# A DeepNorm layer norm whose last step is split between ScalarE and POOL

## The chip, the cores and the metric

The kernel runs on one core of a Trainium2 chip. The metric is the device time of one execution in microseconds (us), lower is better. The engines named below are TensorE (PE, with its weight loads as PEld), VectorE (DVE), ScalarE (ACT), GpSimd (POOL) and SyncE (SP). Each works through its own list of instructions in order and waits for others by semaphores. PSUM is where the matmuls write, SBUF is the working memory, and DMAs move data between SBUF and the chip's main memory.

## The reference, cut to what matters

One layer of a decoder is computed for 1024 prompt tokens and 32 sample tokens, each of width 1024: adaLN modulation, a gated mixer beside sparse attention, a first post-norm, a mixture of experts, a second post-norm. The change touches only the second norm:

```
def layer_norm(x, g, b):
    xf = x.astype(jnp.float32)
    mu = jnp.mean(xf, axis=-1, keepdims=True)
    var = jnp.mean(jnp.square(xf - mu), axis=-1, keepdims=True)
    y = (xf - mu) * lax.rsqrt(var + LN_EPS)
    return (y * g.astype(jnp.float32) + b.astype(jnp.float32)).astype(x.dtype)

    f = hier_moe(h.reshape(B * T, D), w_group_router, w_expert_router, w_gate, w_up, w_down).reshape(B, T, D)
    x = layer_norm(DEEPNORM_ALPHA * x + gate2 * f, ln2_g, ln2_b)
```

hier_moe gives each token the weighted sum of the results of its two experts.

## The kernel before, in words

The program is a row of stages, each closed by a barrier of all engines. The longest by far is the expert stage, in which the weights of 32 experts stream in; it writes the experts' rows to the memory tensor ys_dram. The last stage, the combine stage, is the one changed. It works on nine tiles of tokens, numbered t = 0 to 8: eight of 128 rows, and the last of 32 rows (the sample tokens). x1, the layer's input to this norm, lies in the SBUF tensor mixT (x_s for the last tile).

For each tile the engines do the following, with the line numbers of the kernel before:

- POOL issues two indirect DMAs (L2142), which gather the two experts' rows of each token from ys_dram into y1 and y2. Each has four buffers. The first four tiles are gathered at the start, and tile t+4 in POOL's step t, once the matmul of tile t has freed the buffer.
- PE adds the two, weighted, into PSUM by matmuls against diagonal matrices (L2166), eight matmul records a tile.
- DVE multiplies PSUM by the gate into fx (L2198, called **gate** below), and adds ALPHA times x1 in place (L2208, **residual**).
- ACT computes the sum (L2177), the negative mean (L2179) and the sum of squared deviations (L2183) of the row: together **the statistics**.
- POOL makes the reciprocal deviation of it, with two instructions on one column: times 1/D plus EPS (L2152), to the power of minus a half (L2154).
- DVE, two tiles later in its own list, subtracts the mean and multiplies by the vector ln2_g, in place (L2202, **centre**), and at last multiplies by the reciprocal deviation and adds the vector ln2_b into yo (L2214, **last step**).
- SP sends yo to the output by a DMA (L2129), four buffers deep.

The order on every engine is that of the Python loops; no scheduler moves anything. In DVE's step t stand: gate of t, centre of t-2, residual of t, last step of t-2. In POOL's step t: the two gathers of tile t+4, then the two small instructions of tile t. The small columns nmean and rstd rotate through three buffers.

Of the kernel before, what the change touches and what calls it, by code (L numbers as in the profile page):

```python
# [9 lines left out]
ALU = mybir.AluOpType  # L10
ACT = mybir.ActivationFunctionType
AX = mybir.AxisListType.X

P = 128
# [41 lines left out]
def rows(t):  # L56
    return P if t < TILES else NS
# [50 lines left out]
def step_kernel(nc, a, outs):  # L108
# [20 lines left out]
    with ExitStack() as keep, ExitStack() as tail:  # L129
        def sb(ctx, name, shape, dt=F32):  # L130
            return ctx.enter_context(nc.sbuf_tensor(name, shape, dt))

        def sem(ctx, name):
            return ctx.enter_context(nc.semaphore(name))
# [5 lines left out]
        def c(name, r=P):  # L140
            n, w = at[name]
            return const[0:r, n:n + w]
# [13 lines left out]
        bias = sb(tail, "bias", [P, bias_at[TILES - 1]])  # L156
# [1143 lines left out]
        TA = TILES + 1  # L1300
        with ExitStack() as ctx:
# [38 lines left out]
            def wide(y):  # L1340
                return y.rearrange("p (c n) -> p c n", n=P)

            def x1_of(t, r, b):
                return mixT[:, :, t * P:(t + 1) * P] if t < TILES else wide(z[0:r, b, :])
# [750 lines left out]
        with ExitStack() as ctx:  # L2095
            y1 = sb(ctx, "y1", [P, 4, D])
            y2 = sb(ctx, "y2", [P, 4, D])
            fx = sb(ctx, "fx", [P, 2, D])
            dev = sb(ctx, "dev", [P, 2, D])
            yo = sb(ctx, "yo", [P, 4, D])  # L2100
            nmean = sb(ctx, "nmean", [P, 3, 1])

            def wide(y):
                return y.rearrange("p (c n) -> p c n", n=P)

            def x1_of(t):
                return mixT[:, :, t * P:(t + 1) * P] if t < TILES else wide(x1_s[:, :])
            rstd = sb(ctx, "rstd", [P, 3, 1])
            y_tile = [outs[0][0, t * P:(t + 1) * P, :] for t in range(TILES)] + [outs[1].rearrange("b t d -> (b t) d")]
            g_y = [sem(ctx, f"g_y{i}") for i in range(4)]  # L2110
            g_f = sem(ctx, "g_f")
            g_gated = sem(ctx, "g_gated")
            g_res = sem(ctx, "g_res")
            g_sum = sem(ctx, "g_sum")
            g_mean = sem(ctx, "g_mean")
            g_sq = sem(ctx, "g_sq")
            g_eps = sem(ctx, "g_eps")
            g_rs = sem(ctx, "g_rs")
            g_ctr = sem(ctx, "g_ctr")
            g_out = sem(ctx, "g_out")  # L2120
            g_st = [sem(ctx, f"g_st{i}") for i in range(4)]

            with nc.Block() as block:  # L2123
                @block.sync
                def _(sp):
                    for t in range(TA):
                        r = rows(t)
                        sp.wait_ge(g_out, t + 1)
                        sp.dma_start(y_tile[t], yo[0:r, t % 4, :]).then_inc(g_st[t % 4], 16)  # L2129
                    for i in range(4):  # L2130
                        sp.wait_ge(g_st[i], 16 * len(range(i, TA, 4)))

                @block.gpsimd
                def _(pool):
                    g = nc.gpsimd

                    def gather(t):
                        r = rows(t)
                        if t >= 4:
                            pool.wait_ge(g_f, t - 3)  # L2140
                        for k, y in enumerate((y1, y2)):
                            g.indirect_dma_start(out=y[0:r, t % 4, :], out_offset=None, in_=ys_dram[:, :],  # L2142
                                                 in_offset=bass.IndirectOffsetOnAxis(ap=slot[0:r, k, t:t + 1].bitcast(U32), axis=0)).then_inc(g_y[t % 4], 16)

                    for t in range(4):
                        gather(t)
                    for t in range(TA):
                        r, m = rows(t), rstd[0:rows(t), t % 3, :]
                        if t + 4 < TA:
                            gather(t + 4)  # L2150
                        pool.wait_ge(g_sq, t + 1)
                        g.tensor_scalar(m, m, 1.0 / D, EPS, ALU.mult, ALU.add).then_inc(g_eps, 1)  # L2152
                        pool.wait_ge(g_eps, t + 1)
                        g.tensor_tensor(m, m, c("minushalf", r)[:, 0:1], ALU.pow).then_inc(g_rs, 1)  # L2154

                @block.tensor
                def _(pe):
                    pe.wait_ge(g_diag, 2 * TA)
                    for t in range(TA):
                        r = rows(t)  # L2160
                        pe.wait_ge(g_y[t % 4], 32 * (t // 4 + 1))
                        if t >= 4:
                            pe.wait_ge(g_gated, t - 3)
                        for k, y in enumerate((y1, y2)):
                            for half in range(2):
                                last = nc.tensor.matmul(bank[2 * (t % 4) + half][0:r, :], diag[0:r, k, t, 0:r], y[0:r, t % 4, half * 512:(half + 1) * 512],  # L2166
                                                        start=(k == 0), stop=(k == 1))
                        last.then_inc(g_f, 1)

                @block.scalar  # L2170
                def _(act):
                    for t in range(TA):
                        r, x, m = rows(t), x1_of(t), nmean[0:rows(t), t % 3, :]
                        act.wait_ge(g_res, t + 1)
                        if t >= 3:
                            act.wait_ge(g_out, t - 2)
                        nc.scalar.activation(wide(dev[0:r, 0, :]), x, ACT.Copy, accum_out=m).then_inc(g_sum, 1)  # L2177
                        act.wait_ge(g_sum, t + 1)
                        nc.scalar.activation(m, m, ACT.Copy, scale=-1.0 / D).then_inc(g_mean, 1)  # L2179
                        act.wait_ge(g_mean, t + 1)  # L2180
                        if t >= 1:
                            act.wait_ge(g_sq, t)
                        nc.scalar.activation(wide(dev[0:r, 1, :]), x, ACT.Square, bias=m, accum_out=rstd[0:r, t % 3, :]).then_inc(g_sq, 1)  # L2183

                @block.vector
                def _(dve):
                    v = nc.vector
                    dve.wait_ge(g_v, 32)
                    for t in range(TA + 2):
                        if t < TA:  # L2190
                            r, x = rows(t), x1_of(t)
                            dve.wait_ge(g_f, t + 1)
                            if t == TILES:
                                dve.wait_ge(g_gv, 16 * SEQS)
                            gate = vec2["gate2"] if t < TILES else gate2_s
                            if t >= 2:
                                dve.wait_ge(g_res, t - 1)
                            v.tensor_tensor(fx[0:r, t % 2, :], psum[0:r, 1024 * (t % 4):1024 * (t % 4) + 1024], gate[0:r, :], ALU.mult).then_inc(g_gated, 1)  # L2198
                        if t >= 2:
                            r2, x2 = rows(t - 2), x1_of(t - 2)  # L2200
                            dve.wait_ge(g_sq, t - 1)
                            v.scalar_tensor_tensor(out=x2, in0=x2, scalar=nmean[0:r2, (t - 2) % 3, :], in1=wide(vec2["ln2_g"][0:r2, :]),  # L2202
                                                   op0=ALU.add, op1=ALU.mult).then_inc(g_ctr, 1)
                        if t < TA:
                            dve.wait_ge(g_gated, t + 1)
                            if t == TILES:
                                dve.wait_ge(g_x, 16)
                            v.scalar_tensor_tensor(out=x, in0=x, scalar=ALPHA, in1=wide(fx[0:r, t % 2, :]), op0=ALU.mult, op1=ALU.add).then_inc(g_res, 1)  # L2208
                        if t >= 2:
                            dve.wait_ge(g_ctr, t - 1)  # L2210
                            dve.wait_ge(g_rs, t - 1)
                            if t >= 6:
                                dve.wait_ge(g_st[(t - 2) % 4], 16 * ((t - 2) // 4))  # L2213
                            v.scalar_tensor_tensor(out=wide(yo[0:r2, (t - 2) % 4, :]), in0=x2, scalar=rstd[0:r2, (t - 2) % 3, :], in1=wide(vec2["ln2_b"][0:r2, :]),  # L2214
                                                   op0=ALU.mult, op1=ALU.add).then_inc(g_out, 1)


_INS = ['x_prompt', 'x_sample', 'cache_k', 'cache_v', 'cache_kidx', 'page_table', 'c_prompt', 'c_sample',
# [21 lines left out]
```

## Time and profile before

| what | value |
| --- | --- |
| median of 3 runs | 1548.54 us |
| the three runs | 1543.58, 1548.54, 1548.98 us |
| the profiled execution, its own time | 1544.46 us |
| its span, first to last instruction | 1542.2 us |
| combine stage in it, first gather to the end | 1479.9 to 1542.2 us |
| busy shares of the whole span: PE, DVE, ACT, POOL | 91%, 37%, 24%, 21% |

The shares are averages over stages with different limits. The combine stage is about 62 us at the end of the program, so a reader should look at that stretch alone: what each engine does from 1479.9 us on, what it waits for, and which piece of work ended last.

### The profile page before, as it was taken

What the parts mean: (1) busy time and instruction counts of PE and PEld (TensorE: products, weight loads), DVE (VectorE), ACT (ScalarE), POOL (GpSimd) and SP (SyncE); (2) the same over time, 40 slices, a digit from 0 to 9 for tenths busy, and PEclk for the clock granted to TensorE, in tenths of its full rate; (3) what the DMA queues carried; (4) which work ended last, traced back from release to release, by engine and by line L of the source; (5) the groups of instructions that cost most, each with busy time, mean ns of one, the idle gap of its engine ahead of it and who ended that gap; (6) DMA issues with size and microseconds to landing.
All of it is one profiled execution on the core that took longest, in us unless ns stands there. A gap on an engine that the chain in (4) does not pass through costs nothing. (4 is left out here: it accounts for less than half of the span.)

```text
span 1542.2 us, 25014 instructions
## 1 busy us (share of the span) xinstructions
PE 1405.9 (91%) x9464; PEld 667.2 (43%) x9464; DVE 572.6 (37%) x1266; ACT 371.7 (24%) x827; POOL 324.3 (21%) x495
## 2 busy tenths in 40 slices
PE   4979999999999899994399999999999999999954
PEld 1644444444566544542244444444444444444421
DVE  1246978993556277436601111111101101010128
ACT  1333544511676411110011111111111111111114
POOL 0217545667000024321000000000000000000046
PEclk8999999999999999996599999999999999999977
DMA  8808222112120434214679999999999999999755
GB/s 325 306 17 277 91 71 85 62 62 71 46 78 17 113 123 159 71 45 155 264 288 387 389 402 405 408 409 405 399 409 406 407 404 398 405 404 395 278 165 185
DMA packets 96365, 377.29 MB, mean 245 GB/s; under 512 B 19567, under 2 KB 37039, under 8 KB 82988
## 3 DMA queue, kind: packets, MB, share of 16 engines
q1 hardware_dynamic: 72924, 319.15, 53.6%
q10 hardware_dynamic: 16384, 32.52, 6.2%
q0 software_dynamic: 6992, 24.78, 5.2%
q8 instruction: 38, 0.62, 0.2%
q14 instruction: 27, 0.22, 0.0%
HBM read 340.59 MB, written 35.81 MB: 244 GB/s over the span
## 5 line engine op out<-in xcount | busy, mean ns | idle before, releaser
L1894 PE MATMUL psum<-wgu,xgT 128*32 128x256 f32 (+1 forms) x3840 | 429.2, 453 | 5.6 <-DMA wgu<-in_w_up_dram 4.7
L1894 PEld LDWEIGHTS psum<-wgu,xgT 128*32 128x32 f32 (+1 forms) x3840 | 170.9, 119 | 261.8 <-issue 212.7
L678 PE MATMUL psum<-w_sb,mixT 128*128 128x512 f32 x512 | 227.0, 596 | 0.0
L1903 PE MATMUL psum<-wd,hidT 128*32 128x256 f32 (+1 forms) x1920 | 220.7, 454 | 0.0
L678 PEld LDWEIGHTS psum<-w_sb,mixT 128*128 128x128 f32 x512 | 94.7, 190 | 120.6 <-issue 107.9
L1943 POOL DMA_INDIRECT xg<-h_dram,tokens x33 | 30.4, 922 | 548.9 <-PE psum L1886 500.4
L1903 PEld LDWEIGHTS psum<-wd,hidT 128*32 128x32 f32 (+1 forms) x1920 | 79.7, 118 | 127.5 <-issue 101.0
L2057 DVE TENSOR_TENSOR hid<-silu,psum 128x256 f32<-128x256 f32 x40 | 16.9, 422 | 281.1 <-ACT silu L2003 281.1
L1453 PE MATMUL psum<-w_o,mixT 128*128 128x512 f32 x256 | 111.6, 594 | 1.1 <-PEq L1165 1.1
L980 DVE TENSOR_SCALAR_CACHE_REDUCE above<-bias,cand 128x384 int8<-128x384 f32 (+3 forms) x128 | 108.3, 846 | 4.6
L2003 ACT ACTIVATE silu<-psum 128x256 f32<-128x256 f32 x40 | 15.3, 383 | 322.6 <-PE psum L1894 322.6
L1453 PEld LDWEIGHTS psum<-w_o,mixT 128*128 128x128 f32 x256 | 48.1, 190 | 60.7 <-issue 60.7
L2078 DVE COPY yy<-psum 128x256 f32<-128x256 f32 x32 | 13.6, 424 | 157.5 <-PE psum L1903 157.5
L2059 DVE TENSOR_TENSOR hid<-silu,psum 128x128 f32<-128x128 f32 x40 | 11.5, 288 | 123.4 <-ACT silu L2005 123.4
L2166 PE MATMUL psum<-y,diag 128*128 128x512 f32 (+1 forms) x72 | 35.1, 646 | 22.0 <-DMA y<-ys_dram,slot 22.0
L1886 PE MATMUL psum<-const,xg 96*128 96x96 f32 x328 | 42.6, 273 | 11.8 <-DMA xg<-h_dram,tokens 11.8
L795 ACT ACTIVATE prob<-prob,nmin 128x128 f32<-128x128 f32 (+7 forms) x64 | 48.7, 766 | 0.0
L1886 PEld LDWEIGHTS psum<-const,xg 96*128 96x128 f32 x328 | 40.0, 205 | 12.0 <-DMA xg<-h_dram,tokens 12.0
L2028 ACT ACTIVATE yy<-psum 128x512 f32<-128x512 f32 x32 | 19.1, 597 | 105.1 <-PE psum L1903 105.1
L633 PE MATMUL psum<-w_idx,mixT 128*128 128x324 f32 (+1 forms) x144 | 44.2, 463 | 0.0
L600 PE MATMUL psum<-const,prob 128*128 128x128 f32 x288 | 41.7, 283 | 1.1 <-ACT qT L916 0.2
L2005 ACT ACTIVATE silu<-psum 128x128 f32<-128x128 f32 x40 | 11.1, 277 | 129.2 <-PE psum L1894 129.2
(375 smaller groups left out, 1609.6 us busy)
## 6 DMA issues: line engine op xcount, KB each, us to landing
wgu<-in_w_gate_dram SPq DMA_DIRECT2D x40, 2048.0 KB, 17.7
wgu<-in_w_up_dram SPq DMA_DIRECT2D x40, 2048.0 KB, 22.5
wd<-in_w_down_dram SPq DMA_DIRECT2D x40, 2048.0 KB, 23.4
ada_b<-in_w_ada_dram ACTq DMA_DIRECT2D x16, 1024.0 KB, 4.9
ys_dram<-yy ACTq DMA_DIRECT2D x80, 128.0 KB, 8.5
ys_dram<-zero SPq DMA_DIRECT2D x22, 384.0 KB, 4.9
ada_a<-in_w_ada_dram SPq DMA_DIRECT2D x4, 2048.0 KB, 15.2
w_sb<-in_w_in_dram SPq DMA_DIRECT2D x4, 2048.0 KB, 10.2
```

What stands on the lines that cost most here:

```text
L600: last = nc.tensor.transpose(bank[BTB[n % 3]][:, col:col + P], src, c("ident"))
L633: last = nc.tensor.matmul(bank[2 + n % 2][0:r, 0:IDX_W], mixT[:, k, t * P:t * P + r], w_idx[:, k, :], start=(k == 0), stop=(k == DC - 1))
L678: last = nc.tensor.matmul(bank[2 + n % 2], mixT[:, k, t * P:(t + 1) * P], w_sb[:, k, n0:n0 + 512], start=(k == 0), stop=(k == DC - 1))
L795: s.activation(x, x, ACT.Exp, bias=nmin[:, e:e + 1], scale=-1.0, accum_out=den[:, e:e + 1]).then_inc(b_exp, 1)
L980: then(v.tensor_scalar(above[:, 0:(t + 1) * P], score_of(t), cand[:, n:n + 1], 0.0, ALU.is_lt, ALU.add, accum_out=under[:, n:n + 1]))
L1453: last = nc.tensor.matmul(out[half], mixT[:, k, t * P:(t + 1) * P], w_o[:, k, half * 512:(half + 1) * 512], start=(k == 0), stop=(k == DC ...
L1886: last = nc.tensor.transpose(bank[1 if k < 4 else 7][:, (k % 4) * CAP:(k % 4 + 1) * CAP], x[:, k, :], c("ident", CAP)[:, 0:CAP])
L1894: last = nc.tensor.matmul(out[m * j:m * j + m, 0:2 * w], xgT[:, b, k, first:first + m], wgu[:, b, :, k, w * j:w * j + w], start=(k == 0), ...
L1903: last = nc.tensor.matmul(out[m * j:m * j + m, 0:w], hT(k), wd[:, b, k, w * j:w * j + w], start=(k == 0), stop=(k == KD - 1))
L1943: nc.gpsimd.indirect_dma_start(out=xg[:, e % 2, :], out_offset=None, in_=h2_dram[:, :], in_offset=bass.IndirectOffsetOnAxis(ap=tokens[0:CA ...
L2028: s.activation(yy1[:, b, :], bank[4], ACT.Copy).then_inc(f_y1, 1)
L2166: last = nc.tensor.matmul(bank[2 * (t % 4) + half][0:r, :], diag[0:r, k, t, 0:r], y[0:r, t % 4, half * 512:(half + 1) * 512], start=(k == ...
```

## The change

The last step, one DVE instruction with two operands of 128x1024 elements (x1 centred, and ln2_b) and a column as scalar, becomes two instructions. ACT multiplies the centred tile by the column rstd and writes yo (an ACTIVATE with Copy and scale, placed behind the statistics of the tile two further on), and POOL adds ln2_b to yo in place (a TENSOR_TENSOR, placed at the end of POOL's step, two tiles later). DVE keeps gate, centre and residual. The output DMA now waits for POOL's addition. The columns nmean and rstd get a fourth buffer, and POOL waits at its start for the loads of ln2_g and ln2_b, as DVE still does.

```diff
-            nmean = sb(ctx, "nmean", [P, 3, 1])
+            nmean = sb(ctx, "nmean", [P, 4, 1])
...
+                    def add(t):
+                        r = rows(t)
+                        pool.wait_ge(g_scale, t + 1)
+                        g.tensor_tensor(yo[0:r, t % 4, :], yo[0:r, t % 4, :], vec2["ln2_b"][0:r, :], ALU.add).then_inc(g_out, 1)
+
+                    pool.wait_ge(g_v, 32)
                     for t in range(4):
                         gather(t)
...
                         pool.wait_ge(g_eps, t + 1)
                         g.tensor_tensor(m, m, c("minushalf", r)[:, 0:1], ALU.pow).then_inc(g_rs, 1)
+                        if t >= 2:
+                            add(t - 2)
+                    for t in (TA - 2, TA - 1):
+                        add(t)
...
+                    def scale(t):
+                        r = rows(t)
+                        act.wait_ge(g_ctr, t + 1)
+                        act.wait_ge(g_rs, t + 1)
+                        if t >= 4:
+                            act.wait_ge(g_st[t % 4], 16 * (t // 4))
+                        nc.scalar.activation(wide(yo[0:r, t % 4, :]), x1_of(t), ACT.Copy, scale=rstd[0:r, t % 4, :]).then_inc(g_scale, 1)
+
                     for t in range(TA):
...
                         act.wait_ge(g_res, t + 1)
-                        if t >= 3:
-                            act.wait_ge(g_out, t - 2)
+                        if t >= 4:
+                            act.wait_ge(g_scale, t - 3)
...
+                        if t >= 2:
+                            scale(t - 2)
+                    for t in (TA - 2, TA - 1):
+                        scale(t)
...
-                        if t >= 2:
-                            dve.wait_ge(g_ctr, t - 1)
-                            dve.wait_ge(g_rs, t - 1)
-                            if t >= 6:
-                                dve.wait_ge(g_st[(t - 2) % 4], 16 * ((t - 2) // 4))
-                            v.scalar_tensor_tensor(out=wide(yo[0:r2, (t - 2) % 4, :]), in0=x2, scalar=rstd[0:r2, (t - 2) % 3, :], in1=wide(vec2["ln2_b"][0:r2, :]),
-                                                   op0=ALU.mult, op1=ALU.add).then_inc(g_out, 1)
```

On POOL, in its steps t = 2 to 4, the order before is this (L2142 a gather, L2152 and L2154 the two small instructions):

```order
L2142 DMA y<-ys_dram,slot 128x1024 x2
L2152 TENSOR_SCALAR rstd<-rstd 128x1
L2154 TENSOR_TENSOR rstd<-rstd,const 128x1
L2142 DMA y<-ys_dram,slot 128x1024 x2
L2152 TENSOR_SCALAR rstd<-rstd 128x1
L2154 TENSOR_TENSOR rstd<-rstd,const 128x1
L2142 DMA y<-ys_dram,slot 32x1024 x2
```

On POOL at the same place the order after is this (the gather is now L2143, the small ones L2159 and L2161, and L2149 is the addition of ln2_b):

```order
L2143 DMA y<-ys_dram,slot 128x1024 x2
L2159 TENSOR_SCALAR rstd<-rstd 128x1
L2161 TENSOR_TENSOR rstd<-rstd,const 128x1
L2149 TENSOR_TENSOR yo<-yo,v2ln_b 128x1024
L2143 DMA y<-ys_dram,slot 128x1024 x2
L2159 TENSOR_SCALAR rstd<-rstd 128x1
L2161 TENSOR_TENSOR rstd<-rstd,const 128x1
L2149 TENSOR_TENSOR yo<-yo,v2ln_b 128x1024
L2143 DMA y<-ys_dram,slot 32x1024 x2
```

One addition now stands ahead of the gathers of tile 7, and two ahead of those of tile 8.

On POOL at the end of its list, from the small instructions of the last tile (32 rows) on, the order after is this:

```order
L2159 TENSOR_SCALAR rstd<-rstd 32x1
L2161 TENSOR_TENSOR rstd<-rstd,const 32x1
L2149 TENSOR_TENSOR yo<-yo,v2ln_b 128x1024 x2
L2149 TENSOR_TENSOR yo<-yo,v2ln_b 32x1024
L2124 UNCONDITIONAL_BRANCH
```

Three additions now follow the last reciprocal deviation, where before the list ended with it.

## Rows read from the trace of the kernel before

**Rows 1.** Chain of waits, its end: start us, us, what held the end.
```profile
1502.90 1.49 POOL rstd L2154
...
1505.88 8.90 DMA y<-ys_dram,slot
...
1514.82 5.19 PE psum L2166 x8
...
1531.01 4.33 POOL rstd L2152
...
1538.56 1.27 DVE yo L2214
```

**Rows 2.** Busy time by stretch: us, PE, PEld, DVE, ACT, POOL (instructions), clock, DMA.
```profile
1504.00:1520.00 16.00, 10.93 (x22) 4.45 (x21) 13.93 (x12) 9.21 (x18) 13.11 (x15) 0.89 0.87 295
1520.00:1542.00 22.00, 6.97 (x16) 1.92 (x15) 19.00 (x16) 7.78 (x15) 10.21 (x7) 0.68 0.28 108
```

**Rows 3.** Timeline, POOL, combine stage: start us, us, engine, line, operation, [idle before it].
```profile
1481.17 0.95 POOL L2142 DMA_INDIRECT y<-ys_dram,slot  x1 [0.30 <-issue]
...
1504.58 1.00 POOL L2142 DMA_INDIRECT y<-ys_dram,slot  x1 [0.18 <-issue]
1505.88 2.38 POOL L2142 DMA_INDIRECT y<-ys_dram,slot  x1 [0.30 <-issue]
...
1508.75 0.55 POOL L2154 TENSOR_TENSOR rstd<-rstd,const 128x1 f32<-128x1 f32 x1
...
1519.52 0.19 POOL L2152 TENSOR_SCALAR rstd<-rstd 128x1 f32<-128x1 f32 x1 [0.88 <-ACT dev L2183]
1519.79 0.55 POOL L2154 TENSOR_TENSOR rstd<-rstd,const 128x1 f32<-128x1 f32 x1
```

**Rows 4.** Timeline, combine stage: a small POOL instruction beside DVE's steps.
```profile
1530.48 1.26 DVE L2202 SCALAR_TENSOR_TENSOR mixT<-mixT,nmean,v2ln_g 128x1024 f32<-128x1024 f32 x1
...
1531.01 4.32 POOL L2152 TENSOR_SCALAR rstd<-rstd 128x1 f32<-128x1 f32 x1 [1.17 <-ACT dev L2183]
...
1534.01 1.27 DVE L2202 SCALAR_TENSOR_TENSOR mixT<-mixT,nmean,v2ln_g 128x1024 f32<-128x1024 f32 x1
```

**Rows 5.** Timeline, the first norm's stage, where POOL meets a DVE step.
```profile
563.37 2.35 POOL L1537 TENSOR_TENSOR shift<-shift,h 128x1024 f32<-128x1024 f32 x1
564.03 2.77 DVE L1607 SCALAR_TENSOR_TENSOR z<-xr,z 128x1024 f32<-128x1024 f32 x1
565.68 3.34 POOL L1538 TENSOR_TENSOR scale<-scale,ln_g 128x1024 f32<-128x1024 f32 x1
...
578.83 2.35 DVE L1607 SCALAR_TENSOR_TENSOR z<-xr,z 128x1024 f32<-128x1024 f32 x1
580.18 3.21 POOL L1551 TENSOR_TENSOR mixT<-mixT,ln_b 128x1024 f32<-128x1024 f32 x1
```

**Rows 6.** Timeline, DVE, combine stage: one tile's four steps and the next one's first.
```profile
1505.01 1.27 DVE L2202 SCALAR_TENSOR_TENSOR mixT<-mixT,nmean,v2ln_g 128x1024 f32<-128x1024 f32 x1
1506.21 1.22 DVE L2208 SCALAR_TENSOR_TENSOR mixT<-mixT,fx 128x1024 f32<-128x1024 f32 x1
1507.34 1.27 DVE L2214 SCALAR_TENSOR_TENSOR yo<-mixT,rstd,v2ln_b 128x1024 f32<-128x1024 f32 x1
1508.54 1.21 DVE L2198 TENSOR_TENSOR fx<-psum,v2gate 128x1024 f32<-128x1024 f32 x1
1509.67 1.27 DVE L2202 SCALAR_TENSOR_TENSOR mixT<-mixT,nmean,v2ln_g 128x1024 f32<-128x1024 f32 x1
```

**Rows 7.** Timeline, ACT, the statistics of tile 3.
```profile
1507.46 1.06 ACT L2177 ACTIVATE dev<-mixT 128x1024 f32<-128x1024 f32 x1 [2.00 <-DVE mixT L2208]
...
1508.87 1.15 ACT L2183 ACTIVATE dev<-mixT,nmean 128x1024 f32<-128x1024 f32 x1
1509.93 0.19 ACT L2183 ACTIVATION_READ_ACCUMULATOR dev<-mixT,nmean 128x1 f32 x1
```

**Rows 8.** One line's instructions: the loads of ln2_g and ln2_b, and their landing.
```profile
L1915 SPq DMA_DIRECT2D v2ln_b<-in_ln_b_dram x1: 432/432/432, 756.8 to 756.8; - x1
...
DMA to landing us min/median/max: 5.3/7.1/8.9
```

**Rows 9.** Timeline, POOL, the first norm's stage: a product and an addition of this size, alone.
```profile
681.82 2.37 POOL L1549 TENSOR_TENSOR mixT<-z,ln_g 128x1024 f32<-128x1024 f32 x1 [3.45 <-DVE h L1628]
...
684.26 2.34 POOL L1551 TENSOR_TENSOR mixT<-mixT,ln_b 128x1024 f32<-128x1024 f32 x1
```

**Rows 10.** One line's instructions on POOL: duration ns min/median/max, first and last start.
```profile
L1551 POOL TENSOR_TENSOR mixT<-mixT,ln_b x7: 2342/2347/3212, 580.2 to 684.3; 128x1024 f32<-128x1024 f32 x7
L1551 POOL TENSOR_TENSOR z<-z,ln_b x1: 2352/2352/2352, 701.6 to 701.6; 32x1024 f32<-32x1024 f32 x1
```

More of the change, by code:

```diff
@@ L2107, in x1_of @@
                 return mixT[:, :, t * P:(t + 1) * P] if t < TILES else wide(x1_s[:, :])
-            rstd = sb(ctx, "rstd", [P, 3, 1])
+            rstd = sb(ctx, "rstd", [P, 4, 1])
             y_tile = [outs[0][0, t * P:(t + 1) * P, :] for t in range(TILES)] + [outs[1].rearrange("b t d -> (b t) d")]
@@ L2120, in step_kernel @@
             g_out = sem(ctx, "g_out")
+            g_scale = sem(ctx, "g_scale")
             g_st = [sem(ctx, f"g_st{i}") for i in range(4)]
@@ L2147, in _ @@
                     for t in range(TA):
-                        r, m = rows(t), rstd[0:rows(t), t % 3, :]
+                        r, m = rows(t), rstd[0:rows(t), t % 4, :]
                         if t + 4 < TA:
@@ L2171, in _ @@
                 def _(act):
+                    def scale(t):
[5 more added lines that the diff above has]
+                        nc.scalar.activation(wide(yo[0:r, t % 4, :]), x1_of(t), ACT.Copy, scale=rstd[0:r, t % 4, :]).then_inc(g_scale, 1)
                     for t in range(TA):
-                        r, x, m = rows(t), x1_of(t), nmean[0:rows(t), t % 3, :]
+                        r, x, m = rows(t), x1_of(t), nmean[0:rows(t), t % 4, :]
                         act.wait_ge(g_res, t + 1)
-                        if t >= 3:
-                            act.wait_ge(g_out, t - 2)
+                        if t >= 4:
+                            act.wait_ge(g_scale, t - 3)
                         nc.scalar.activation(wide(dev[0:r, 0, :]), x, ACT.Copy, accum_out=m).then_inc(g_sum, 1)
@@ L2182, in _ @@
                             act.wait_ge(g_sq, t)
-                        nc.scalar.activation(wide(dev[0:r, 1, :]), x, ACT.Square, bias=m, accum_out=rstd[0:r, t % 3, :]).then_inc(g_sq, 1)
+                        nc.scalar.activation(wide(dev[0:r, 1, :]), x, ACT.Square, bias=m, accum_out=rstd[0:r, t % 4, :]).then_inc(g_sq, 1)
+                        if t >= 2:
+                            scale(t - 2)
+                    for t in (TA - 2, TA - 1):
+                        scale(t)
                 @block.vector
@@ L2201, in _ @@
                             dve.wait_ge(g_sq, t - 1)
-                            v.scalar_tensor_tensor(out=x2, in0=x2, scalar=nmean[0:r2, (t - 2) % 3, :], in1=wide(vec2["ln2_g"][0:r2, :]),
+                            v.scalar_tensor_tensor(out=x2, in0=x2, scalar=nmean[0:r2, (t - 2) % 4, :], in1=wide(vec2["ln2_g"][0:r2, :]),
                                                    op0=ALU.add, op1=ALU.mult).then_inc(g_ctr, 1)
```

## The prediction

> **What bounds the kernel now.** I read the chain of waits first, from its end [rows 1]. It says who holds the last 62 us, the combine stage: POOL's list up to the gathers of tile 6, their landing (8.90 us), PE's tile 6, and from 1520.0 us on mostly DVE, with one POOL instruction of 4.33 us between. The last instruction is DVE's last step of tile 8, 1538.56 + 1.27 = 1539.83 us, and the span ends at 1542.2, that is 2.37 us later, when its output has landed.
>
> Then the busy times by stretch [rows 2]: from 1504 to 1520 us DVE is busy 13.93 and POOL 13.11 of 16 us. Both are nearly full there, and that is the point on which the change turns: it takes work from the one and gives it to the other. From 1520 to 1542 us DVE is busy 19.00 of 22 us, ACT 7.78, POOL 10.21. POOL's 10.21 is seven small instructions, and most of it is not work but standing still: the first of a pair takes 0.19 us where nothing disturbs it [rows 3], and 4.32 us elsewhere [rows 4].
>
> So the reader should ask what POOL stands still for. That instruction [rows 4] begins at 1531.01 and ends at 1535.33, just when DVE's run of centre, residual, last step and centre ends (1534.01 + 1.27 = 1535.28). Those four DVE steps read two SBUF operands each. The gate step reads one of its operands from PSUM, and a POOL instruction beside it is not stretched (the second of a small pair at 1508.75 takes 0.55 us [rows 3], beside the gate of 1508.54 [rows 6]). The stage of the first norm shows the same with large POOL instructions [rows 5]: a DVE step of two SBUF operands, of the kind that takes 1.22 us alone [rows 6], took 2.77 us, ending 1.08 us after POOL's product of 563.37 had ended (565.72), and POOL's next product, begun at 565.68, took 3.34 us in place of 2.35. The pair at 578.83 and 580.18 repeats it (2.35 and 3.21 us). One waits for the other's whole instruction.
>
> The Trainium skill, SBUF — State Buffer, section Who interferes with whom, states this as a rule: DVE's second port pair is POOL's only one, a DVE instruction with two SBUF inputs contends with a POOL instruction that reads SBUF, and the loser blocks for the whole instruction. The trace agrees [rows 4, 5]. The same section infers that such a DVE instruction does not hold up POOL's descriptors for a gather; the gather at 1505.88 took 2.38 us against 0.95 alone [rows 3], so here the measurement speaks otherwise. By the page DVE's steps could run beside the gathers' whole 7.5 us, room for six steps in place of the four of the sum below, and the sum would be 2 x 0.92 = 1.8 us less, an estimate.
>
> **What it removes.** DVE loses nine last steps of 1.27 us. A tile on DVE goes from 4.66 us (centre at 1505.01 to centre at 1509.67 [rows 6]) to about 3.5.
>
> **What it adds on ACT.** Nine products of 128x1024, between 1.06 us (the plain copy with a sum) and 1.15 us (the square with a column as operand) each [rows 7]. ACT waits 2.00 us per tile for the residual [rows 7], so they fit where it idles; if DVE ran at 3.5 us a tile, ACT's 2.66 (1507.46 to 1510.12) + 1.1 = 3.8 would be a little longer, still less than POOL's tile below. The new waits on ACT (centre, reciprocal deviation, output buffer) have the next tile's statistics queued behind them; all three are met early, except late in the stage, where POOL is behind. I cost ACT's part at nothing, under POOL's cover; without that cover it would be at most 9 x 0.3 us.
>
> **What costs nothing.** POOL's new first wait, for ln2_b: the loads were issued at 756.8 us and landed within 8.9 us, some 700 us earlier [rows 8]. The fourth buffer of the two columns only loosens a wait of ACT.
>
> **What it adds on POOL.** Nine additions of 1024 elements. Alone each takes 2.34 to 2.37 us with 0.07 between two [rows 9]; I take 2.42 with the gap; the last tile's 32 rows make it no shorter (2.352 us [rows 10]). They stand ahead of the gathers of tile 7 and 8, of all small instructions from tile 3 on, and SP's outputs wait for them in order. Now the sum for POOL, from the end of the second small instruction of tile 1 at 1502.90 + 1.49 = 1504.39 us [rows 1], up to which the lists of both kernels are the same:
> - three pairs of gathers, 6 x (0.95 + 0.30) = 7.5 us [rows 3];
> - seven pairs of small instructions, 0.82 us (1519.52 to 1520.34) and a gap of 0.18 each [rows 3]: 7.0 us;
> - nine additions: 21.8 us.
>
> Together 36.3 us, so that the last addition ends at 1540.7 us if POOL never waits for anything. With 2.37 us for the last output the span is 1543.1, 0.9 us over 1542.2. This is a floor: whatever DVE gains, POOL alone takes as long as the whole stage did.
>
> Above the floor comes what POOL and DVE cost each other. From 1504.4 us on DVE still has eight centres and six residuals to do, 14 steps of some 1.22 us or 17.1 us, all with two SBUF operands and all needed before the last addition. They lie free only beside a part of POOL's work that doesn't read SBUF. The gather shows such a part: it waits until 1507.43, when the residual of 1506.21 ends, and needs 0.83 us more [rows 3, 6]. Six gathers have 5.0 us of it, the room of about four steps. The other ten meet an addition or a small instruction. The price of one meeting is 3.21 - 2.35 = 0.86 to 3.34 - 2.35 = 0.99 us [rows 5], 0.92 in the middle: 9.2 us. Bounds: if the gaps between POOL's instructions took most of the steps, the sum could stay near the floor, at +1 us; if all 14 steps stood in line with POOL's work, +0.9 + 17.1 = +18 us. A run like that of the small instruction [rows 4], where DVE's steps follow each other and POOL doesn't get in between, leans to the upper end; the rows with large instructions [rows 5] are nearest to the new case, so I take theirs: 0.9 + 9.2 = **+10.1 us**.
>
> Where the old stall goes: the wait for tile 6's rows [rows 1] no longer holds the end, since POOL is late with everything after it; PE waits longer for tiles 7 and 8 and that costs nothing more while POOL is behind.
>
> **From the span to the time.** The profiled execution took 1544.46 us, 2.3 over its span; the three timed runs took 1543.58, 1548.54 and 1548.98, median 1548.54, so the profiled one is 4.1 under the median and near the fastest. The middle of these four is 1546.5. Forecast: 1546.5 + 10.1 = **1556.6 us**.
>
> **The rivals.**
> - *POOL's floor holds* (not slower by what can be measured): DVE's steps slip into POOL's gaps, and the meetings cost little. It decides at 6.8 us of meetings, that is at 7 of the 14 steps: below it the loss stays under 0.5% (7.7 us, about what a measurement of this kernel can tell from no change). For it: DVE has slack once its list is shorter, and its steps may queue behind an addition at no cost to POOL. Against: POOL lost time each time [rows 4, 5]. It gives +1 to +7, some 1550 us.
> - *DVE's relief pays* (faster): the stretch from 1520 us is DVE's, and three of its steps less would end it 3.5 us earlier, 1543 us. It needs nine additions in less than 21.8 - 0.9 = 20.9 us with no meeting at all, 2.3 us each; the eight additions of that size in the trace are all 2.34 us or longer [rows 10].
> - *POOL is starved*: centre and residual follow each other, POOL gets in behind both only (2.4 us a tile, after the run of [rows 4], in place of one meeting of 0.9), and the gathers of tiles 7 and 8, pushed back by one and two additions, leave PE idle. +14 to +18 us, 1561 to 1565.
> - *The step doesn't split as said*, so that ACT becomes the bound: ACT at 3.8 us a tile from tile 3's 1507.46 us on [rows 7] is through six tiles at 1530.3 and two more products at 1532.6; it gives no time of its own above the floor.
>
> **How the numbers follow.** Forecast case (+7 to +14) 0.6; floor holds 0.22; starved 0.15; relief 0.03. The range reaches from the floor rival's middle to the starved rival's upper part, on either median: 1548.5 to 1566. Slower by over 0.5%: 0.74 (forecast case nearly whole, and starved); within 0.5%: 0.24; faster by over 0.5%: 0.02.
>
> **What would show it.** In the changed profile the chain of waits should run along POOL from about 1505 us to the end, with additions of 2.35 us and some of over 3; POOL should be busy nearly the whole stretch after 1505, and DVE have steps of 2 to 3.4 us in place of 1.2. The last three additions should follow one another at 2.4 us after the last reciprocal deviation. If instead additions all take 2.35 us and POOL idles, the floor rival holds; if small POOL instructions show 2 us and more in every step, the starved one. The forecast is wrong if POOL's additions run much under 2.3 us, or if DVE's steps run beside them unstretched.

## The result, and the profile after

The changed kernel is slower by 0.4%: 1550.99 us in the median of 20 runs against 1544.51 us for the kernel before in as many, a ratio of 1.004 with a 95% interval of 1.0025 to 1.0055, that is 4 to 8.5 us. The profiled execution has a span of 1549.2 us against 1542.2.

Single times of either kernel scatter by several us, so below each kernel is also judged by its **stage length**, from the start of POOL's first gather to the end of the span in the profiled execution: 1542.2 - 1479.9 = 62.3 us before, 1549.2 - 1480.2 = 69.0 us after. Each stage length is that of one execution.

The busy time by stretch of the changed kernel answers to [rows 2] (same columns):

```profile
1504.00:1520.00 16.00, 12.73 (x29) 5.00 (x28) 16.00 (x12) 14.03 (x24) 14.55 (x12) 1.00 0.68 223
1520.00:1549.00 29.00, 5.29 (x12) 1.02 (x10) 12.97 (x9) 13.19 (x20) 25.73 (x18) 0.61 0.33 126
```

Read the third and the fifth figure behind the length: DVE has 12.97 us of the last 29, POOL 25.73. Before, DVE had 19.00 of 22 and POOL 10.21. The bound has changed hands. The end of the chain of waits says it piece by piece (start us, us, what), and answers to [rows 1]:

```profile
1507.28 0.55 POOL rstd L2161
1507.84 2.33 POOL yo L2149
1510.17 0.17 issue
1510.35 1.79 POOL y L2143
...
1515.15 2.94 POOL yo L2149
...
1524.49 1.06 POOL rstd L2159
1525.55 0.07 issue
1525.63 1.41 POOL rstd L2161
...
1539.94 2.31 POOL yo L2149
1542.25 2.29 POOLq L2124
1544.54 2.30 POOL yo L2149
```

From 1503.4 us to the last addition it is all POOL: additions (L2149), gathers (L2143) and small instructions (L2159, L2161), with no wait for data between. The last three pieces are the three additions behind the last reciprocal deviation (the view names the second by POOL's queue), 6.9 us in which of all other work only ACT's product of tile 8 is left, and the outputs. DVE's own list ended at 1536.05 us.

Why some of these pieces are longer than others is seen where they lie beside DVE's steps. Two places from the timelines of POOL and DVE (L2225 is the centre, L2231 the residual):

```profile
1507.82 2.35 POOL L2149 TENSOR_TENSOR yo<-yo,v2ln_b 128x1024 f32<-128x1024 f32 x1
1508.20 3.06 DVE L2225 SCALAR_TENSOR_TENSOR mixT<-mixT,nmean,v2ln_g 128x1024 f32<-128x1024 f32 x1
1510.35 1.79 POOL L2143 DMA_INDIRECT y<-ys_dram,slot  x1 [0.17 <-issue]
```
```profile
1522.51 2.98 DVE L2225 SCALAR_TENSOR_TENSOR mixT<-mixT,nmean,v2ln_g 128x1024 f32<-128x1024 f32 x1
1524.49 1.05 POOL L2159 TENSOR_SCALAR rstd<-rstd 128x1 f32<-128x1 f32 x1
1525.42 1.21 DVE L2231 SCALAR_TENSOR_TENSOR mixT<-mixT,fx 128x1024 f32<-128x1024 f32 x1
1525.63 1.41 POOL L2161 TENSOR_TENSOR rstd<-rstd,const 128x1 f32<-128x1 f32 x1
```

The centre at 1508.20 stands until the addition ends at 1510.17 and needs 1.09 us more; the gather at 1510.35 then stands until the centre ends at 1511.26 and needs 0.88 more. The small instruction at 1524.49, 0.19 us alone, ends 0.05 us after the centre beside it. These are the meetings of [rows 5]: a POOL instruction and a DVE step of two SBUF operands come together, and one stands until the other ends. Now POOL stands so in each of its steps from t = 3 to 7, once or more.

### The profile page after: what moved, and what is told of

Read it like the earlier page. It is cut to its first block and busy times, and to the rows that moved or that the text cites. A ratio compares the mean times of both kernels' runs of the same rounds, so it can differ in the third digit from the quotient of the medians.

```text
span 1549.2 us, 25022 instructions
## 1 busy us (share of the span) xinstructions
PE 1408.5 (91%) x9464; PEld 667.5 (43%) x9464; DVE 567.9 (37%) x1257; ACT 380.8 (25%) x836; POOL 340.3 (22%) x504
```

## The experiments

All have the stage of one of the two kernels, changed as the lines shown say (they are cut to what matters). The table has the stage length (from each run's profile, one execution) and the ratio to the kernel before, timed on the same chip. For e5 and e6 the two disagree: their stage lengths, taken as a change of the whole time, lie outside the timed intervals. Those of the others lie inside.

| run | what it is | stage, us | ratio to before, 95% interval |
| --- | --- | --- | --- |
| before | | 62.3 | |
| after | split on all nine tiles | 69.0 | 1.004 [1.0025, 1.0055] |
| e1_dve_adds | ACT multiplies, DVE adds | 59.8 | 0.9988 [0.9961, 1.0015] |
| e2_thin_adds | after, POOL adds 64 of 1024 columns | 57.8 | 0.9976 [0.9958, 0.9995] |
| e3_fx_psum | after, gate's result in PSUM | 67.6 | 1.0035 [1.0007, 1.0062] |
| e4_no_meeting | after, gate's result and ln2_g in PSUM | 60.5 | 0.9979 [0.9953, 1.0005] |
| e5_before_psum | before, the same two in PSUM | 60.3 | 0.9962 [0.9944, 0.9979] |
| e6_late_adds | after, additions two steps later | 69.1 | 1.0006 [0.9978, 1.0034] |
| e7_mix | split on tiles 2 to 5 | 67.5 | 1.0022 [1.0004, 1.004] |
| e8_mix_psum | e7 with the two in PSUM | 56.5 | 0.9957 [0.9935, 0.9978] |
| e9_mix5_psum | e8 on tiles 1 to 5, last addition later | 58.1 | 0.9975 [0.9958, 0.9992] |
| e10_rows32 | e1, tile 6's residual on 32 rows | 61.1 | one execution only |
| e11_mix_early | split on tiles 0 to 3 | 63.5 | 0.9999 [0.9979, 1.0019] |

**e1: ACT's part alone.** POOL has its old list.

```diff
-                        if t >= 2:
-                            add(t - 2)
-                    for t in (TA - 2, TA - 1):
-                        add(t)
...
+                        if t >= 3:
+                            r3 = rows(t - 3)
+                            dve.wait_ge(g_scale, t - 2)
+                            v.tensor_tensor(yo[0:r3, (t - 3) % 4, :], yo[0:r3, (t - 3) % 4, :], vec2["ln2_b"][0:r3, :], ALU.add).then_inc(g_out, 1)
```

> ACT's part of the change alone: ACT multiplies by the reciprocal deviation as in the changed kernel, but DVE, not POOL, adds ln2_b to yo (one step later in its list than the old last step stood). Stage length is counted from POOL's first gather to the end of the span: 62.3 us before, 69.0 us in the changed kernel. Theory (the loss is POOL's: its longer list, plus ten meetings with DVE steps): DVE has four steps a tile again and POOL its old list, so the stage is 62 to 64 us, the last addition being one ACT product later. Rival (the detour over ACT and its waits cost the time): 66 us or more.

59.8 us, below the theory's span and far from the rival's: the way over ACT does not make the loss. It is not free, since three of ACT's products stand on the run's chain of waits (1.05, 1.05 and 1.16 us). That the stage is 2.5 us under the kernel before was not foreseen. The first DVE addition comes one step later than the old last step did, and POOL's list shows what that frees (timeline, POOL, tile 6's gathers and the small instruction ahead of them):

```profile
1499.65 0.57 POOL L2156 TENSOR_TENSOR rstd<-rstd,const 128x1 f32<-128x1 f32 x1
1500.40 1.00 POOL L2143 DMA_INDIRECT y<-ys_dram,slot  x1 [0.18 <-issue]
1501.70 0.97 POOL L2143 DMA_INDIRECT y<-ys_dram,slot  x1 [0.30 <-issue]
```

The same three took 1.49, 1.00 and 2.38 us before [rows 1, 3]. Tile 6's matmuls then begin 29.6 us after the first gather (1507.11 - 1477.5), before it was 34.9 (1514.82 - 1479.9), and DVE no longer waits for them. Of these 5.3 us the three instructions give 2.3, an earlier start of the three 0.8, and a shorter landing 2.1: from the end of the last gather to the matmuls it is 4.4 us (1507.11 - 1502.67) against 6.6 before (1514.82 - 1508.26). Why the landing is shorter no run isolates. The timed ratio can't tell 2.5 us from none.

**e2: the additions' length.** The run leaves ln2_b out of 960 of the 1024 columns.

```diff
-                        g.tensor_tensor(yo[0:r, t % 4, :], yo[0:r, t % 4, :], vec2["ln2_b"][0:r, :], ALU.add).then_inc(g_out, 1)
+                        g.tensor_tensor(yo[0:r, t % 4, 0:64], yo[0:r, t % 4, 0:64], vec2["ln2_b"][0:r, 0:64], ALU.add).then_inc(g_out, 1)
```

> The changed kernel with POOL's nine additions cut to the first 64 of 1024 columns, so ln2_b is left out of the other 960 columns. Same instructions, same waits, same order. Theory (POOL's list sets the end): the list loses 9 times some 2.1 us, DVE becomes the bound with three steps a tile, and the stage is 57 to 60 us against 62.3 before and 69.0 changed. Rival (the waits over two more engines cost the time, not the additions' length): 66 us or more.

57.8 us, inside the theory's span. The waits over two more engines are the same as in the changed kernel, and yet the stage is shorter than before: they do not make the loss. What costs is that POOL is occupied. It also shows what DVE's relief is worth if POOL's part were nearly free: 4.5 us.

**e3 and e4: the meetings.** e3 lets the gate write back to PSUM, so that the residual reads one SBUF operand:

```diff
-                            pe.wait_ge(g_gated, t - 3)
+                            pe.wait_ge(g_res, t - 3)
...
-                            v.tensor_tensor(fx[0:r, t % 2, :], psum[0:r, 1024 * (t % 4):1024 * (t % 4) + 1024], gate[0:r, :], ALU.mult).then_inc(g_gated, 1)
+                            v.tensor_tensor(psum[0:r, 1024 * (t % 4):1024 * (t % 4) + 1024], psum[0:r, 1024 * (t % 4):1024 * (t % 4) + 1024], gate[0:r, :], ALU.mult).then_inc(g_gated, 1)
```

e4 has this with three PSUM buffers, and ln2_g in the two banks set free:

```diff
-                               in1=wide(vec2["ln2_g"][0:r2, :]),
+                               in1=wide(psum[0:r2, 3072:4096]),
...
+                    act.wait_ge(g_v, 32)
+                    nc.scalar.activation(psum[:, 3072:4096], vec2["ln2_g"][:, :], ACT.Copy).then_inc(g_pg, 1)
```

> The changed kernel with the gate step writing its result back to PSUM in place of SBUF, so that the residual reads one SBUF operand and not two; POOL's list is untouched. Theory (POOL loses 0.8 us at each meeting with a DVE step that reads two SBUF operands; in the changed kernel's trace six of the ten meetings are with the centre step and four with the residual): four meetings go, stage 69.0 - 3.2 = 65.8, between 64.5 and 67. Rival (POOL's stretched instructions are not due to DVE's second SBUF operand): 69 us.

> As the kernel with the gate's result in PSUM, and ln2_g also copied to PSUM once, so that no DVE step of the stage reads two SBUF operands (PE then has three PSUM buffers for tiles and not four); POOL's list is that of the changed kernel. Theory: all ten meetings go, 8.1 us: stage 61 us (60 to 62.5), about that of before, with every addition at 2.35 us. Rival (the list's length alone makes the loss): 69 us, or 67 at least.

e4 came out as the theory said, at 60.5 us, 8.5 us less than the changed kernel with the same list on POOL. Its timelines of POOL and DVE show additions, gathers and small instructions at their undisturbed lengths beside DVE steps at theirs:

```profile
1512.35 1.00 POOL L2144 DMA_INDIRECT y<-ys_dram,slot  x1 [0.17 <-issue]
...
1515.50 2.36 POOL L2150 TENSOR_TENSOR yo<-yo,v2ln_b 128x1024 f32<-128x1024 f32 x1
...
1523.47 0.19 POOL L2160 TENSOR_SCALAR rstd<-rstd 128x1 f32<-128x1 f32 x1
```
```profile
1510.51 1.27 DVE L2230 SCALAR_TENSOR_TENSOR mixT<-mixT,nmean,psum 128x1024 f32<-128x1024 f32 x1
...
1515.15 1.21 DVE L2236 SCALAR_TENSOR_TENSOR mixT<-mixT,psum 128x1024 f32<-128x1024 f32 x1
```

So the meetings are shown to be the loss: where no DVE step reads two SBUF operands, no POOL instruction is stretched. (e5 below gives the other half: with these operands in PSUM the change costs 0.2 us of stage, 60.5 against 60.3, in place of 6.7; the timed ratios of the two don't differ clearly.) e3 missed: 67.6 and not 65.8 us. I had taken away the meetings with the residual and thought the others would stay. (I counted four; by where each stretch ends the trace has three, which would give 66.6 us, still too little.) They didn't: POOL came earlier to the centres, and one small instruction stood for 2.89 us (timeline, POOL):

```profile
1517.98 3.19 POOL L2149 TENSOR_TENSOR yo<-yo,v2ln_b 128x1024 f32<-128x1024 f32 x1
1521.26 2.89 POOL L2159 TENSOR_SCALAR rstd<-rstd 128x1 f32<-128x1 f32 x1
```

Added up as below, POOL's stretches are 7.9 us in e3 against 8.1 in the changed kernel. Meetings can't be subtracted one by one; only when the last kind is gone does the price go.

**e5: what they cost in the kernel before.** The two edits of e4 in the kernel before; the last step still reads two SBUF operands.

> The kernel before with the gate's result and ln2_g in PSUM, so that only the last step still reads two SBUF operands; nothing goes to ACT or POOL. Theory (before, too, POOL stood still beside DVE's steps, and the gathers of tile 6 came late for it): POOL's gathers are shorter, tile 6 lands some 2 us earlier, and the stage ends at DVE's pace, 59.5 to 61.5 us against 62.3. Rival (POOL's standing still was covered): 62.3 us.

60.3 us and a ratio below 1, as the theory said. By the stage the kernel before paid 2 us for meetings too; by the timed runs e5 is faster by more, 3.2 to 8.7 us, and where the rest comes from is not shown.

**e6: is it the late gathers?** The additions stand two steps later, behind all gathers.

```diff
-                        if t >= 2:
-                            add(t - 2)
-                    for t in (TA - 2, TA - 1):
-                        add(t)
+                        if t >= 4:
+                            add(t - 4)
+                    for t in range(TA - 4, TA):
+                        add(t)
```

> The changed kernel with each addition two steps later in POOL's list, so that all gathers stand ahead of the first addition; the number of instructions is the same. Theory (POOL's list as a whole sets the end): the order doesn't matter much, stage 67 to 70 us; gathers and PE end some 5 us earlier, which buys nothing. Rival (the gathers of tiles 7 and 8, queued behind additions, make the loss): 65 us or less.

69.1 us: in this execution the order buys nothing, and POOL's list as a whole sets the end. Five additions now stand behind the last small instruction (1534.93 + 11.53 us). The timed runs do not bear it out: against the kernel before they give 3.4 us faster to 5.3 us slower, some 5 us better than the changed kernel at the edge of the noise. So a gain from the order stays possible.

**e7, e11: the split on four tiles only.** The condition for a tile is `t in ON_POOL`, for ACT's product and POOL's addition, and DVE keeps its old last step for the others.

```diff
+            ON_POOL = (2, 3, 4, 5)
...
-                        if t >= 2:
-                            add(t - 2)
+                        if t - 2 in ON_POOL:
+                            add(t - 2)
...
+                        if t >= 2 and t - 2 not in ON_POOL:
+                            dve.wait_ge(g_ctr, t - 1)
```

> The split for tiles 2 to 5 only: ACT and POOL do their last step, DVE does that of tiles 0, 1, 6, 7 and 8 in its old way; the columns nmean and rstd have a buffer for each tile. All gathers then stand ahead of the first addition. Theory (POOL has room only after its gathers and before the last tiles): POOL's list loses five additions, 12 us, and no longer sets the end; DVE does four last steps less, 5 us, but meetings remain: stage 60 to 63 us. Rival (any addition on POOL costs more than it saves): over 64 us.

> The split for tiles 0 to 3 in place of 2 to 5, both operands in SBUF as in the kernel before. With tiles 2 to 5 the stage was 67.5 us, and the trace showed two things: tile 6's rows came late, since DVE's last step of tile 0 still stood beside POOL's gathers, and two additions stood among the last tiles' small instructions, where DVE's last steps took 3.3 us each. Theory: here neither is so, and the stage is 59 to 62 us. Rival (any four additions on POOL among DVE steps of two SBUF operands cost this much): 65 us or more.

e7 fell to the rival, with 67.5 us. Two things are in its trace. Tile 6's matmuls began at 1510.75, 34.4 us after the first gather as in the kernel before, with a slow PE behind it (8 matmuls in 6.75 us, before 5.19), so DVE stood 6.06 us. And two additions were still to come among the last tiles' small instructions (timelines of POOL and DVE, L2246 is the last step):

```profile
1526.44 3.74 POOL L2170 TENSOR_TENSOR rstd<-rstd,const 128x1 f32<-128x1 f32 x1
1530.14 2.34 POOL L2158 TENSOR_TENSOR yo<-yo,v2ln_b 128x1024 f32<-128x1024 f32 x1
```
```profile
1530.26 3.31 DVE L2246 SCALAR_TENSOR_TENSOR yo<-mixT,rstd,v2ln_b 128x1024 f32<-128x1024 f32 x1 [0.50 <-issue]
...
1535.27 3.30 DVE L2246 SCALAR_TENSOR_TENSOR yo<-mixT,rstd,v2ln_b 128x1024 f32<-128x1024 f32 x1 [0.50 <-DVE mixT L2234]
```

I had counted POOL as having room there, by its length of list; beside DVE steps of two SBUF operands it has none. e11, with the four earliest tiles, should have lacked both. It came to 63.5 us, better than e7 by 4.0 us of stage (the timed intervals overlap) but outside its 59 to 62: tile 6 was early (1511.57, 30.5 us after the first gather), but the additions met DVE's steps in the middle of the stage instead, a last step of 3.30 and a centre of 3.01 us.

**e8, e9: a version that beats both.** e8 is e7 with e4's two operands in PSUM; e9 adds tile 1 to the split and puts tile 5's addition behind the last small instruction.

> The split for tiles 2 to 5, with the gate's result and ln2_g in PSUM, so that of DVE's steps only the five remaining last steps read two SBUF operands. Theory: POOL's list without meetings and five additions short, DVE four last steps short: stage 56 to 59 us against 62.3 before, that is 3 to 6 us faster than before. Rival (the gathers' landing or PE's pace sets the end): 60 us or more.

> The kernel with the split for tiles 2 to 5 and two operands in PSUM had a stage of 56.5 us, with DVE busy without a gap up to its end and POOL's addition of tile 5 standing ahead of the last tile's small instructions. Here tile 1 is split too and the addition of tile 5 stands behind the last small instruction. Theory (DVE sets the end there): one DVE step of 1.2 us less, stage 54.5 to 56 us; against the kernel before a ratio near 0.995. Rival (the addition of tile 1 ahead of the gathers of tile 8 makes these late): 57 us or more.

e8 has the shortest stage of all, 56.5 us, with a ratio of 0.9957 [0.9935, 0.9978] to the kernel before. The same four additions that cost 5 us in e7 come with 5.8 us less here, of which e5 has 2.0 without any addition on POOL; the timed runs do not tell e8 from e5 (0.9957 and 0.9962). Meetings are left where a last step stands beside POOL, as that of tile 7 beside the addition of tile 5 (timeline, DVE):

```profile
1527.41 2.86 DVE L2251 SCALAR_TENSOR_TENSOR yo<-mixT,rstd,v2ln_b 128x1024 f32<-128x1024 f32 x1
```

By its chain of waits the bound is not DVE, as e9's theory had it: from 1511.06 to 1524.58 us the chain lies on ACT, 3.6 us a tile.

e9 missed, 58.1 us, which is in its rival's range. The rival's way is in the trace: the chain of waits runs from the addition of tile 1 over tile 8's gathers and PE, and DVE stood 0.82 us for tile 8. At the end the moved addition met DVE's last step (timelines of POOL and DVE):

```profile
1528.60 2.33 POOL L2159 TENSOR_TENSOR yo<-yo,v2ln_b 128x1024 f32<-128x1024 f32 x1
```
```profile
1529.18 2.84 DVE L2249 SCALAR_TENSOR_TENSOR yo<-x_s,rstd,v2ln_b 32x1024 f32<-32x1024 f32 x1
```

But neither puts e9 behind e8. A meeting of this size is in e8 too, and DVE's list ended 53.1 us after the first gather (1532.02 - 1478.96), in e8 53.9 (1532.76 - 1478.88). What is longer is the time from there to the end, 5.1 us against 2.6. SP sends the outputs in the order of the tiles, so those of tiles 6 and 7 waited for the addition of tile 5, which ended at 1530.93. The last four outputs so began 52.0 us after the first gather (1530.96 - 1478.96), in e8 50.3 (1529.21 - 1478.88), which is 1.7 us later (timelines of SP, e9 and then e8):

```profile
1530.96 2.88 SPq L2140 DMA_DIRECT2D out_dram<-yo  x4
```
```profile
1529.21 3.91 SPq L2140 DMA_DIRECT2D out_dram<-yo  x4
```

Tile 8's output, the last, took 4.0 us to land in e9 and 2.2 in e8. So by these rows it was the later addition of tile 5 that cost the 1.6 us, by its output; no run tests that alone.

**e10: 32 rows.** In e1 the second small instruction of tiles 6, 7 and 8 began at the same point of a residual step, but took 1.41, 1.41 and 3.74 us. The 32 rows of tile 8 were the suspect.

```diff
+                            if t == 6:
+                                r = NS
+                                x = mixT[0:NS, :, t * P:(t + 1) * P]
                             v.scalar_tensor_tensor(out=x, in0=x, scalar=ALPHA, in1=wide(fx[0:r, t % 2, :]), op0=ALU.mult, op1=ALU.add).then_inc(g_res, 1)
```

> The kernel in which DVE adds ln2_b, with the residual step of tile 6 done on its first 32 rows only, so 96 rows of that tile are left out. In that kernel the second small POOL instruction began 0.21 us after the start of a residual step in tiles 6, 7 and 8 and took 1.41, 1.41 and 3.74 us; tile 8's residual is the one of 32 rows. Theory A (after a DVE step of 32 rows POOL doesn't get in before the next DVE steps): tile 6's takes 2.5 us or more, tile 7's stays at 1.41. Theory B (tile 8's took long for another reason, such as the order of waits there): tile 6's stays at 1.4 us.

The timelines of e1 (POOL) and e10 (POOL and DVE) beside each other:

```profile
1516.16 1.41 POOL L2156 TENSOR_TENSOR rstd<-rstd,const 128x1 f32<-128x1 f32 x1
1519.93 0.73 POOL L2154 TENSOR_SCALAR rstd<-rstd 128x1 f32<-128x1 f32 x1 [2.37 <-ACT dev L2193]
1520.75 1.41 POOL L2156 TENSOR_TENSOR rstd<-rstd,const 128x1 f32<-128x1 f32 x1
...
1525.35 3.74 POOL L2156 TENSOR_TENSOR rstd<-rstd,const 128x1 f32<-128x1 f32 x1
```
```profile
1526.07 2.54 POOL L2156 TENSOR_TENSOR rstd<-rstd,const 128x1 f32<-128x1 f32 x1
...
1529.84 3.48 POOL L2154 TENSOR_SCALAR rstd<-rstd 128x1 f32<-128x1 f32 x1 [1.23 <-ACT dev L2193]
1533.40 0.55 POOL L2156 TENSOR_TENSOR rstd<-rstd,const 128x1 f32<-128x1 f32 x1
```
```profile
1525.86 1.21 DVE L2225 SCALAR_TENSOR_TENSOR mixT<-mixT,fx 32x1024 f32<-32x1024 f32 x1
1526.99 1.21 DVE L2229 TENSOR_TENSOR yo<-yo,v2ln_b 128x1024 f32<-128x1024 f32 x1
...
1529.26 1.26 DVE L2216 SCALAR_TENSOR_TENSOR mixT<-mixT,nmean,v2ln_g 128x1024 f32<-128x1024 f32 x1
```

The centre of e1 that belongs to 1519.93 (DVE):

```profile
1519.35 1.27 DVE L2216 SCALAR_TENSOR_TENSOR mixT<-mixT,nmean,v2ln_g 128x1024 f32<-128x1024 f32 x1
```

Tile 6's instruction went from 1.41 to 2.54 us: it no longer got in when the residual ended, but one step later. So theory A's number for tile 6 came. Its other half, that tile 7 stays as it was, did not: its first small instruction took 3.48 us beside steps of 128 rows. It had begun 0.58 us into a centre (1529.84 - 1529.26), and so had the one of e1 (1519.93 - 1519.35) that took 0.73. So a POOL instruction is passed over without a step of 32 rows too, and the point at which it comes does not decide it. Whether the 32 rows made tile 6's longer stays open.

## Why the prediction was right, and where its size was off

**The range held, and partly by its width.** 1550.99 us lies in it, and the kernel is slower, as forecast. But 6.5 us more is in the floor rival's stretch (+1 to +7) and not in the forecast case (+7 to +14); only the span, +7.0, reaches the border.

**The bound and the mechanism held.** The chain of waits runs along POOL, additions take 2.35 us or near 3, centres up to 3.1, and the last three additions follow each other, as said. e2 and e4 show it from two sides: POOL's occupation is the loss, and the meetings are the part above POOL's bare list. That the order of the list is not, e6's trace says and its timed runs leave open. The Trainium skill's rule (SBUF — State Buffer, section Who interferes with whom) that two SBUF inputs on DVE contend with a POOL instruction that reads SBUF agrees with e4, where one operand less ends it. Its inference that descriptors of a gather are not held up does not: the first gathers of tiles 7 and 8 took 1.79 and 1.74 us in the changed kernel and 1.00 and 0.94 in e4. That the sum by this inference of the Trainium skill, 1.8 us less than mine, lies nearer to the measured time is chance, since the gathers did stand.

**POOL's bare list, said to be 36.3 us from 1504.39 us on, was 34.4.** The starting point was the same to 0.01 us, by luck: the stage began 0.3 us later and tile 0's matmuls took 6.24 us in place of 5.53, which made it 0.9 later, but the last step of tile 0 no longer stood in the way of the small instruction of tile 1 (0.57 us in place of 1.49). From there POOL needs 1546.84 - 1504.39 = 42.45 us, 8.06 of it stretches. My 1.9 us too many were gaps: 0.30 us behind each gather, where the second has 0.07, and 0.18 behind each small pair, where an addition follows at once.

**The meetings were ten, as said, at 0.81 us and not 0.92.** Against their undisturbed lengths, two gathers took 0.84 and 0.79 us more, three first small instructions 0.86 each, three second ones 0.86, 0.86 and 0.93, two additions 0.61 and 0.59: ten, 8.06 us. That the number fits is partly chance: two of the ten are gathers, where I had none, and e3 and e7 show that the count depends on when POOL comes to each step, which I can't predict from a list. The price was mis-sized by the two additions: the other eight cost 0.79 to 0.93 us, near the lower figure of [rows 5] (0.86), but these two came 0.48 and 0.53 us into a DVE step and stood only for what was left of it.

**The sum.** 34.4 + 8.1 in place of 36.3 + 9.2 is 3.0 us less: +7.0 us and not +10.1. The medians differ by 6.5 us.

**From the span to the time.** I took 1546.5 us as the kernel's level before, from four runs; 20 runs have a median of 1544.51. That is 2.0 us of the 5.6 between 1556.6 and 1551.0, the sum is 3.1, and 0.5 is the difference between the profiled span and the medians.

**Chances.** The loss of 0.4% lies under the 0.5% for which I gave 0.74; its interval reaches a little over it. The floor rival's bound, 6.8 us of meetings, was passed with 8.1, but the shorter list gave that back. *DVE's relief* was as little in reach as said: it is worth 4.5 us (e2), if POOL has almost nothing to do for it. (The 3.5 us that I gave it came from three last steps after 1520 us; the trace of before has five.) *Starved* did not come: POOL got in between centre and residual nearly each time. *ACT as the bound* of the loss is excluded by e1 and e2.

**Not said at all** was that the old last step of tile 0 cost the kernel before its late tile 6: where that step stays, tile 6's matmuls begin 34.9 us (before) and 34.4 (e7) after the first gather, where it goes or comes later 29.6 (e1), 30.5 (e11) and 31.1 (the changed kernel). Nor was it said that the kernel before could be improved without giving POOL anything (e5).

## What to carry to other kernels

Before moving work from DVE to POOL, count for each DVE step beside it how many operands it reads from SBUF, and where there are two, add a price for each meeting: here nine additions of 2.35 us took work off an engine that was full and put it, with ten meetings of 0.8 us, on one that then set the end. The Trainium skill (Perfetto Trace Analysis, section Optimizing Scalar/DVE Operations) says that moving work between these two might not help, and the changed kernel, at a ratio of 1.004, agrees. Moving two operands of DVE's steps to PSUM took 2.0 us off the stage (e5), where moving the last step added 6.7. With the operands there, moving four of the nine last steps took off another 3.8 (e8), which the timed runs neither confirm nor exclude.

## What the runs showed of the hardware

A POOL instruction of one column, 0.55 us alone, took 1.41 us when it waited for one DVE step of two SBUF operands, and 3.74 us when DVE's next two came ahead of it again (e1). Which of the two happens is not settled: it followed steps of 32 rows (e1's tile 8, e10's tile 6) but also came beside 128 rows (e10's tile 7, begun at the same point of a centre as e1's tile 7). In e3 a small instruction begun at 1521.26, beside a gate of 32 rows and ahead of a centre that began at 1521.79, took 2.89 us. So a POOL instruction can be held up by a DVE step that begins some tenths of a us after it. It ended at 1524.15, 1.10 us after that centre and about when the next residual ended (1522.98 + 1.20), though that residual reads only one operand from SBUF. Why, no run here shows. In e4, without steps of two SBUF operands, nothing was stretched; how long a stretch lasts beside them stays open.
